# Attention heads: keys stacked high over low part, logits in two full-height passes; values as the stationary side, high and low weights as the moving one

**Profile.** The page is one execution under the profiler, slowest core; times in us unless marked ns, Lnnn a source line. Parts: engine busy times, 40 slices in busy tenths (PEclk is TensorE's granted clock), DMA queues, the critical chain, the costliest instruction groups (busy, mean ns, idle before and its releaser), DMA issues.

```text
span 718.9 us, 10513 instructions; the slowest of 8 cores (706.3 to 718.9 us)
## 1 busy us (share of the span) xinstructions
PE 653.6 (91%) x3884; PEld 575.9 (80%) x3884; DVE 307.1 (43%) x552; ACT 353.3 (49%) x639; POOL 345.8 (48%) x285
## 2 busy tenths in 40 slices
PE   5899899679869799888999999999999999999894
PEld 3888788568758588767789999999989999999673
DVE  3798683347664931213122222232232232332686
ACT  3867672764436633424444445544545433344564
POOL 1100001264434553535564557656777665764773
PEclk9999998989989999999999999999999999999997
DMA  8874862333224447687954454554756534339572
GB/s 228 223 228 135 214 206 59 85 93 114 62 58 116 112 126 159 159 208 165 229 155 140 140 163 146 170 161 139 198 174 165 157 107 131 117 114 243 176 252 74
DMA packets 64421, 109.63 MB, mean 153 GB/s; under 512 B 12231, under 2 KB 17671, under 8 KB 64372
## 3 DMA queue, kind: packets, MB, share of 16 engines
q1 hardware_dynamic: 61920, 103.05, 51.2%
q0 software_dynamic: 1616, 4.69, 2.2%
q10 hardware_dynamic: 836, 1.24, 0.6%
HBM read 107.86 MB, written 6.99 MB: 160 GB/s over the span
## 4 chain that ended last, share of the span: by engine, by line
PE 66%; DVE 13%; ACT 7%; DMA 6%; issue 4%; POOL 2%; SPq 1%; DVEq 0%; ACTq 0%
PE ps L1414 22%; PE ps L1393 5%; PE ps L1395 5%; PE ps L1394 5%; DMA w_raw<-in_x_units 4%; PE ps L1363 4%; PE ps L1364 3%; PE ps L1365 3%; PE ps L1337 3%; PE ps L1338 3%; PE ps L1339 3%; DMA w_raw<-in_w_units 2%; DVE w_lo L961 2%; PE ps L1487 1%; DVE hTa_lo L978 1%
## 5 line engine op out<-in xcount | busy, mean ns | idle before, releaser
L628 POOL TENSOR_TENSOR w_lo<-w_raw,w_hi 128x512 fp32r<-128x512 f32 x221 | 292.4, 1345 | 308.9 <-ACT w_hi L696 308.1
L696 ACT ACTIVATE w_hi<-w_raw 128x512 fp32r<-128x512 f32 (+1 forms) x300 | 180.6, 623 | 191.8 <-PE ps L1395 50.4
L961 DVE TENSOR_TENSOR w_lo<-w_raw,w_hi 128x512 fp32r<-128x512 f32 x85 | 75.6, 906 | 101.0 <-ACT w_hi L696 100.8
L1414 PE MATMUL ps<-hTa_hi,w_hi 128*128 128x352 f32 (+1 forms) x352 | 96.2, 355 | 14.9 <-POOL w_lo L628 9.0
L1414 PE MATMUL ps<-hTa_lo,w_hi 128*128 128x352 f32 (+1 forms) x352 | 89.7, 336 | 0.0
L1393 PE MATMUL ps<-w_hi,hTa_hi 128*128 128x256 f32 x288 | 81.9, 284 | 0.0
L1395 PE MATMUL ps<-w_hi,hTa_lo 128*128 128x256 f32 x288 | 81.0, 281 | 0.0
L1394 PE MATMUL ps<-w_lo,hTa_hi 128*128 128x256 f32 x288 | 80.9, 281 | 0.0
L1414 PE MATMUL ps<-hTa_hi,w_lo 128*128 128x352 f32 (+1 forms) x320 | 80.6, 333 | 0.0
L1414 PEld LDWEIGHTS ps<-hTa_hi,w_hi 128*128 128x128 f32 x352 | 58.2, 195 | 21.8 <-POOL w_lo L628 8.7
L1414 PEld LDWEIGHTS ps<-hTa_lo,w_hi 128*128 128x128 f32 x352 | 59.6, 194 | 0.0
(11 more groups left out here) (268 smaller groups left out, 1225.0 us busy)
## 6 DMA issues: line engine op xcount, KB each, us to landing
w_raw<-in_w_units SPq DMA_DIRECT2D x274, 256.0 KB, 3.5
w_raw<-in_x_units SPq DMA_DIRECT2D x32, 256.0 KB, 6.3
over_h<-in_x_t SPq DMA_DIRECT2D x16, 384.0 KB, 6.0
bias_tables<-bias_rows SPq DMA_DIRECT2D x12, 320.0 KB, 7.0
over_v<-in_w_units SPq DMA_DIRECT2D x14, 256.0 KB, 4.0
tab<-bias_tables POOLq DMA_DIRECT2D x12, 256.0 KB, 3.8
over_b<-in_x_t SPq DMA_DIRECT2D x16, 128.0 KB, 6.8
bias_tables<-bias_rows SPq DMA_DIRECT2D x12, 160.0 KB, 6.6
```

The costliest lines, as they stand in the source:

```text
L628: pool.tensor_tensor(low(u), raw(u), r32(w_hi[:, u % PARTS, :]), ALU.subtract).then_inc(lo_pool, 1)
L696: act.activation(dst, src, ACT.Copy).then_inc(hi_done, 1)
L961: dve.tensor_tensor(low(u), raw(u), r32(w_hi[:, u % PARTS, :]), ALU.subtract).then_inc(lo_dve, 1)
L1414: mm = pe.matmul(out_, wt, (thi, tlo)[part], start=first and n == 0 and opens, stop=final and n == len(passes) - 1 and closes)
```

**Starting point.**

- time, median of 2 runs: 718.65 us (715.31 to 721.98)
- the profiled execution's own time: 720.67 us
- its span, slowest core (core 4): 718.9 us
- spans of the eight cores: 706.3 to 718.9 us
- granted TensorE clock, mean of core 4: 0.971
- TensorE busy: 653.6 us (91%), 3884 matmuls
- VectorE, ScalarE, GpSimd busy: 307.1, 353.3, 345.8 us
- chain that ended last, by engine: PE 66%, DVE 13%, ACT 7%, DMA 6%, issue 4%

**Reference program.**

```python
logits = jnp.einsum('bghnqc,bghnkc->bghnqk', qb.astype(jnp.float32), kb.astype(jnp.float32))
logits = logits + bias[None, None, :, None]
logits = jnp.where(mask[None, None, None], logits, NEG_INF)
mx = jnp.max(logits, axis=-1, keepdims=True)
p = jnp.exp(logits - mx)
den = jnp.sum(p, axis=-1, keepdims=True)
o = jnp.einsum('bghnqk,bghnkc->bghnqc', p, vb.astype(jnp.float32)) / den
...
logits = jnp.einsum('bshc,bmhc->bhsm', q.astype(jnp.float32), mk.astype(jnp.float32))
p = jax.nn.softmax(logits, axis=-1)
return jnp.einsum('bhsm,bmhc->bshc', p, mv.astype(jnp.float32)).astype(q.dtype)
```

**Modification.** Keys of a head, so far 64 rows in a tile of high and one of low parts, now fill 128 rows: the high part in the head's own rows, the low part in the other head's. Queries are laid out twice, high over high and low over low. Logits then are two matmuls over all 128 rows instead of three over 64; the product of the two low parts is now included. For the values the stationary side is now the value block, `[v high | v low]` (128 columns), and the moving side is the transposed weights, high and low side by side (256 columns): one matmul a block instead of two. Its result is transposed and in four parts; VectorE adds the two column halves, and one more f32 matmul by two stacked identities adds the row halves and turns the result back. The second head's turns and values come one step earlier, the step "back" two steps after the values, the last pair has one more step, and one early output unit in each section stands later. The tiles and semaphores are renamed accordingly.

```diff
-            take = (3 if g == 1 else 1, 0, 0, 4)[i] + (g == PAIR5 and i == 2)
+            take = (2 if g == 1 else 0, 0, 0, 5)[i] + (g == PAIR5 and i == 2)
...
-LAST_PAIR = {FIRST["o2"] + 3 * s // 2: s for s in range(KT - 1)}
+LAST_PAIR = {FIRST["o2"] + 3 * s // 2: s for s in range(KT)}
...
-AT_Q, AT_LOGITS, AT_TURN, AT_VALUES = 0, (2, 4), ((5, 7), (10, 12)), (9, 14)
+AT_Q, AT_LOGITS, AT_TURN, AT_VALUES, AT_BACK = 0, (2, 4), ((5, 7), (9, 11)), (9, 13), (11, 15)
...
+        def rows_of(hd):
+
+            own, other = slice(hd * DH, (hd + 1) * DH), slice((1 - hd) * DH, (2 - hd) * DH)
+            return own, other
...
-                    last = act.activation(mkT_hi[:, :, :], ps[:, MK_BANK, :].rearrange("p (j c) -> p j c", j=2), ACT.Copy)
+                    for hd in range(2):
+                        own, _ = rows_of(hd)
+                        last = act.activation(mkT[own, :, hd, :], ps[own, MK_BANK, :].rearrange("p (j c) -> p j c", j=2), ACT.Copy)
...
                 elif kind == "dk":
                     h = KEYS // 2
-                    act.wait_ge(k_scaled, 2 * j + 1)
-                    act.activation(kT_hi[:, 0:h], ps[:, DK_BANK[name], 0:h], ACT.Copy).then_inc(k_hi, 1)
-                    act.wait_ge(k_scaled, 2 * j + 2)
-                    last = act.activation(kT_hi[:, h:KEYS], ps[:, DK_BANK[name] + 1, 0:h], ACT.Copy)
+                    for q in range(2):
+                        act.wait_ge(k_scaled, 2 * j + q + 1)
+                        for hd in range(2):
+                            own, _ = rows_of(hd)
+                            last = act.activation(kT[own, hd, q * h:(q + 1) * h], ps[own, DK_BANK[name] + q, 0:h], ACT.Copy)
+                            if (q, hd) != (1, 1):
+                                last.then_inc(k_hi, 1)
...
-                    act.activation(qT_hi[:, :], ps[:, TB, 0:P], ACT.Copy, scale=-DH ** -0.5).then_inc(q_hi, 1)
+                    for hd in range(2):
+                        own, other = rows_of(hd)
+                        act.activation(qT_hi[own, hd, :], ps[own, TB, 0:P], ACT.Copy, scale=-DH ** -0.5)
+                        act.activation(qT_hi[other, hd, :], ps[own, TB, 0:P], ACT.Copy, scale=-DH ** -0.5).then_inc(q_hi, 1)
...
-                            act.activation(pT_hi[:, b0:b0 + nb, :], ps[:, TB, 0:nb * P].rearrange("p (b c) -> p b c", c=P), ACT.Copy).then_inc(p_hi, 1)
+                            act.activation(pT[:, b0:b0 + nb, 0, :], ps[:, TB, 0:nb * P].rearrange("p (b c) -> p b c", c=P), ACT.Copy).then_inc(p_hi, 1)
...
-                    last = dve.tensor_tensor(mkT_lo[:, :, :], mk2, r32(mkT_hi[:, :, :]), ALU.subtract)
+                    for hd in range(2):
+                        own, other = rows_of(hd)
+                        last = dve.tensor_tensor(mkT[other, :, hd, :], mk2[own], r32(mkT[own, :, hd, :]), ALU.subtract)
...
-                    dve.wait_ge(k_hi, j + 1)
-                    dve.tensor_tensor(kT_lo[:, 0:h], ps[:, DK_BANK[name], 0:h], r32(kT_hi[:, 0:h]), ALU.subtract)
-                    dve.wait_ge(evac_act, s)
-                    last = dve.tensor_tensor(kT_lo[:, h:KEYS], ps[:, DK_BANK[name] + 1, 0:h], r32(kT_hi[:, h:KEYS]), ALU.subtract)
+                    for q in range(2):
+                        for hd in range(2):
+                            if (q, hd) == (1, 1):
+                                dve.wait_ge(evac_act, s)
+                            else:
+                                dve.wait_ge(k_hi, 3 * j + 2 * q + hd + 1)
+                            own, other = rows_of(hd)
+                            last = dve.tensor_tensor(kT[other, hd, q * h:(q + 1) * h], ps[own, DK_BANK[name] + q, 0:h],
+                                                     r32(kT[own, hd, q * h:(q + 1) * h]), ALU.subtract)
...
-                    dve.wait_ge(q_hi, a + 1)
-                    dve.scalar_tensor_tensor(qT_lo[:, :], ps[:, TB, 0:P], -DH ** -0.5, r32(qT_hi[:, :]), ALU.mult, ALU.subtract).then_inc(q_lo, 1)
+                    for hd in range(2):
+                        own, other = rows_of(hd)
+                        dve.wait_ge(q_hi, 2 * a + hd + 1)
+                        for rows in (own, other):
+                            last = dve.scalar_tensor_tensor(qT_lo[rows, hd, :], ps[own, TB, 0:P], -DH ** -0.5, r32(qT_hi[own, hd, :]), ALU.mult, ALU.subtract)
+                        last.then_inc(q_lo, 1)
...
-                            dve.tensor_tensor(pT_lo[:, b0:b0 + nb, :], ps[:, TB, 0:nb * P].rearrange("p (b c) -> p b c", c=P),
-                                              r32(pT_hi[:, b0:b0 + nb, :]), ALU.subtract).then_inc(p_lo, 1)
+                            dve.tensor_tensor(pT[:, b0:b0 + nb, 1, :], ps[:, TB, 0:nb * P].rearrange("p (b c) -> p b c", c=P),
+                                              r32(pT[:, b0:b0 + nb, 0, :]), ALU.subtract).then_inc(p_lo, 1)
                     if k == AT_VALUES[hd]:
 
                         dve.wait_ge(exps, n + 1)
                         dve.reciprocal(arden[:, hd:hd + 1], aden[:, hd:hd + 1]).then_inc(den_done, 1)
+                        dve.wait_ge(o_done, n + 1)
+                        parts = ps[:, OB, 0:2 * P].rearrange("p (t c) -> p c t", t=2)
+                        dve.tensor_reduce(sc[:, hd, 0:P], parts, AXX, ALU.add).then_inc(o_summed, 1)
+                    if k == AT_BACK[hd]:
                         dve.wait_ge(den_done, n + 1)
                         c = (2 * g + hd) * DH + (0 if kind == "dil" else X_MEM)
-                        dve.wait_ge(o_done, n + 1)
-                        dve.tensor_scalar(mix[:, c:c + DH], ps[:, OB, DH:2 * DH], arden[:, hd:hd + 1], None, ALU.mult).then_inc(o_half, 1)
-                        dve.wait_ge(o_half, n + 1)
-                        dve.scalar_tensor_tensor(mix[:, c:c + DH], ps[:, OB, 0:DH], arden[:, hd:hd + 1], mix[:, c:c + DH], ALU.mult, ALU.add).then_inc(head_done, 1)
+                        dve.wait_ge(o_back, n + 1)
+                        dve.tensor_scalar(mix[:, c:c + DH], ps[:, OB, 2 * P:2 * P + DH], arden[:, hd:hd + 1], None, ALU.mult).then_inc(head_done, 1)
...
+                if u == FIRST["ga"]:
+                    dve.wait_ge(ident_made, 1)
+                    dve.tensor_tensor(ident2[:, :], ident[:, 0:DH], ident[:, DH:P], ALU.add).then_inc(ident2_made, 1)
...
-                        pe.wait_ge(q_lo, a + 1)
+                        pe.wait_ge(q_lo, 2 * a + hd + 1)
...
-                            khi, klo = (kT_hi[r, c:c + w], kT_lo[r, c:c + w]) if dil else (mkT_hi[r, g, :], mkT_lo[r, g, :])
-                            pe.matmul(out_, qT_hi[r, :], khi, start=True, stop=False)
-                            pe.matmul(out_, qT_hi[r, :], klo, start=False, stop=False)
-                            mm = pe.matmul(out_, qT_lo[r, :], khi, start=False, stop=True)
+                            keys = kT[:, hd, c:c + w] if dil else mkT[:, g, hd, :]
+                            pe.matmul(out_, qT_hi[:, hd, :], keys, start=True, stop=False)
+                            mm = pe.matmul(out_, qT_lo[:, hd, :], keys, start=False, stop=True)
...
-                            pe.wait_ge(q_lo, a + 1)
+                            pe.wait_ge(q_lo, 2 * a + 2)
...
-                            pe.matmul(ps[:, OB, 0:2 * DH], pT_hi[:, b, :], v, start=b == 0, stop=False)
-                            mm = pe.matmul(ps[:, OB, 0:DH], pT_lo[:, b, :], v[:, 0:DH], start=False, stop=b == nb - 1)
+                            mm = pe.matmul(ps[:, OB, 0:2 * P], v, pT[:, b, :, :].rearrange("p t c -> p (t c)"), start=b == 0, stop=b == nb - 1)
                         mm.then_inc(o_done, 1)
+                    if k == AT_BACK[hd]:
+                        pe.wait_ge(o_summed, n + 1)
+                        if n == 0:
+                            pe.wait_ge(ident2_made, 1)
+                        pe.matmul(ps[:, OB, 2 * P:2 * P + DH], sc[:, hd, 0:P], ident2[:, :], start=True, stop=True).then_inc(o_back, 1)
```

More of the change, by code:

```diff
@@ L323, in build @@
         ones = sb("ones", [P, 2])
+        ident2 = sb("ident2", [P, DH])
         wn = sb("wn", [P, 2, KT])
@@ L345, in build @@
             mTb_lo = sb("mTb_lo", [P, KT // 2, P], F32R, ph)
-        mkT_hi = sb("mkT_hi", [P, 2, MEM], F32R)
-        mkT_lo = sb("mkT_lo", [P, 2, MEM], F32R)
+        mkT = sb("mkT", [P, 2, 2, MEM], F32R)
         mvhl = sb("mvhl", [P, 2, N_MEM, 2 * DH], F32R)
@@ L394, in build @@
             sc = sb("sc", [P, 2, KB * P], F32, ph)
-            pT_hi = sb("pT_hi", [P, KB, P], F32R, ph)
-            pT_lo = sb("pT_lo", [P, KB, P], F32R, ph)
+            pT = sb("pT", [P, KB, 2, P], F32R, ph)
             tab = sb("tab", [P, 2, KEYS], F32, ph)
[L398 to L404, removed]
+            qT_hi = sb("qT_hi", [P, 2, P], F32R, ph)
+            qT_lo = sb("qT_lo", [P, 2, P], F32R, ph)
+            used = KB * N_DIL * 2 * DH + 4 * KB * P + 2 * KEYS + 4 * P
+            keep = sb("keep", [P, max(ODD, 2 * KT * (SEQ - TOK_A) + 4 * SEQ + NBLK // 2 * N_GLA * P - used)], F32, ph)
```

(10 more changed lines are left out.)

**Forecast.** The prediction took TensorE to set the pace up to 660 us: 718.65 less 6 us for the ten heads of pairs 0 to 4, plus 1 us for the last pair, gave 713.6; predicted 713.5 us, range 705 to 721.

**Outcome.** Run time went down by 0.79%.

The changed kernel takes 710.98 us (median of 43 runs, 706.30 to 763.62), the kernel before 717.79 us in the same sessions (42 runs, 711.25 to 769.36); the upper ends are runs in which one die was granted a lower clock, and the ratio leaves them out. It is 0.9921, with a 95% interval of 0.9900 to 0.9941: 5.7 us faster (0.0079 x 717.79), between 4.2 and 7.2.

What follows compares the result with a forecast made beforehand.

Steps and rivals of the forecast that it cites:

- TensorE sets the pace there: Windows from 540 to 660 us: TensorE busy for all 30.00 us, so matmul time that falls away comes off the end.
- Logits, 0.32 us less a head: Logits of a dilated head: one pass of 512 and one of 192 columns go, 0.32 us.
- Values, 0.54 us less a head: Values of a dilated head: six matmuls of 256 columns, 0.72 us, replace twelve taking 1.26 us; 0.54 us less.
- The matmul back: After a dilated head's values: the new plain f32 matmul, estimated at 0.25 us, no profile row having its form.
- Memory heads about even: The four memory heads, with two blocks instead of six, come out about even.
- As long as nothing new makes TensorE wait: Condition on the gain up to 660 us: removed matmul time shortens the kernel only if TensorE gets no new wait.
- a rival near it: Eight pairs: TensorE waits 1.5 us each for key and query copies and subtractions, 12 us lost, 725 us; no separate chance.
- The last pair gains nothing and takes 1 us more: From 660 us on: TensorE no longer full, so no gain; a longer path takes 1 us off the total gain.

**Why the total was right and four of its steps were not.**

The forecast was 713.5 us from 718.65, 5 us or 0.7% faster; measured were 0.79% (0.59 to 1.00). The sign and the size of the total held, but through errors that cancel: the logits of ten heads (3.2 us), the memory heads (1.9) and the last pair (1.9) gave some 7 us more than the sum had, and four waits that it did not have took 6.4 us. Attention is done one pair of heads at a time, threaded through the products of four key units and the output units behind them; such a stretch is called a section here, and the four between 530 and 640 us, which run at TensorE's pace, the middle sections. What set the outcome: in a middle section 2.14 us of matmul work went away, and 1.60 us came back as a new wait, because the keys are now copied in four pieces and one output unit was moved behind the last key unit; together they hold up the weights for the next section. With two pieces the wait was 0.48 us, with the unit put back 0.97. Outside the middle, the memory pairs and the last pair gained where nothing was forecast.

- **TensorE sets the pace there, so matmul time comes off the end.** Right. In the kernel before a middle section lasts 25.98 us. Take the wait at the start of its key section off three kernels that carry both halves of the change (its logits and its values), and the same number is left: 25.44 - 1.60 as changed, 24.81 - 0.97 with the output units put back, 24.31 - 0.48 with the keys copied in two pieces, 23.84, 23.84 and 23.83 us.
- **Logits, 0.32 us less a head.** This term was half of what it should have been: with the logits changed alone the section lost 1.28 us of work, 0.64 a head. 0.35 us is the third pass: three passes over all 128 rows took 1.01 us, two 0.66. 0.29 us is a cost of the old layout that the sum had overlooked, as three passes over 64 rows took 1.30 us: between 128-row and 64-row stationary tiles the next weight load isn't hidden. It was to be read in the trace before, where the first 64-row load starts 0.22 us after the load engine fell idle and no earlier than its own matmul (542.64 both), while the next load of the same height runs under the matmul before it (542.75 against 542.98); and the load of the first 128-row tile behind the group starts with its own matmul again (543.85 both). After the change the load of the first logits pass runs 0.16 us ahead of its matmul (539.95 against 540.11). "TensorE: Matmul & The Clock Gate" in the Trainium skill, section "Step-by-step: what each phase is for", says that TensorE pulls a weight load ahead of running matmuls if row groups don't conflict or the load goes to the background buffer; the loads of equal height here agree, the load at a change of height was not pulled ahead.
- **Values, 0.54 us less a head.** Right: six matmuls took 0.71 us where twelve took 1.26, and 0.12 us for 256 columns was the estimate. The matmul back cost 0.14 to 0.17 us in the middle sections, not 0.25. With the values changed alone a middle section lost 0.82 us (two heads).
- **Memory heads about even.** Wrong for the logits, right for the values: the two memory sections fell by 1.89 us together, and by 2.03 with the logits changed alone, by none with the values alone. From the product before a memory head's logits to the one behind them passed 0.75 us, and now 0.35: one pass of 256 columns is 0.12 us of the 0.40, the rest is the height again. For four heads that is 1.6 us.
- **"As long as nothing new makes TensorE wait."** This condition failed, and it is the step that cost most: a wait of 1.60 us ahead of each of four key sections, 6.4 us. Keys are now copied by ScalarE in four pieces of 64 rows, which take 1.91 us, where two pieces of 128 rows took 0.90. Those copies stand in ScalarE's order ahead of the high part of the next key section's first unit (0.63 us), on which GpSimd's low part waits (1.3 us), on which TensorE waits. With two pieces the wait was 0.48 us and the time 705.05 us (ratio to the kernel before 0.987, 0.979 to 0.996). The forecast had a rival near it: TensorE waits 1.5 us in each of eight pairs for the keys and queries that the logits need, 725 us in all. The size and the extra key copies were right, but TensorE did not wait for keys or queries: it waited for weights held up behind the copies, in four sections and not in eight, and at the section's first product, not at the logits.
- **The order of the output units** was not priced at all. Four units ahead of a key section instead of five put that section's first unit ahead of the copies in ScalarE's order; the wait then is 0.97 us, on the subtractions that still read the bank, a section 24.81 us, and the kernel 706.57 us (ratio 0.988, 0.981 to 0.995). So moving the unit cost the changed kernel 0.63 us a section. In the kernel before, with two copies, the same move costs 0.40 us a section and the time doesn't move measurably (ratio 1.002, 0.998 to 1.006). So neither the order nor the number of copies makes the wait alone.
- **The last pair gains nothing and takes 1 us more.** Not borne out: from its query transpose to the end 44.21 us after 45.06 before. The path of the keys did get longer there, as the chain that ended last shows (start, us), first in the kernel before (core 4), then in the changed one (core 1): four subtractions, each behind its copy. Short pieces of waiting are left out.

```profile
669.69 0.48 ACT kT_hi L779
670.19 0.47 DVE kT_lo L1076
...
671.07 3.57 DVE mix L1098
...
658.35 0.47 ACT kT L787
658.84 0.52 DVE kT L1095
659.37 0.53 DVE kT L1095
659.91 0.42 DVE kT L1095
660.44 0.53 DVE kT L1095
661.00 4.15 DVE mix L1116
```

  From the start of the copy to the gating behind it pass 2.65 us, 1.38 before. What made up for it wasn't isolated. The last pair's two heads lost the same kind of matmul work as the others (2.14 us in a middle section), while TensorE's waits of over 0.1 us behind its query transpose grew from 2.05 to 3.55 us (medians over the cores), which would leave 0.6 us of gain as an estimate. But the cores differ by more than that, and the granted clock from 660 to 690 us was lower, 0.94 after 1.00, so this stays open.

The pieces, after against before: 1.9 us from the memory pairs, 2.5 from the five dilated ones (0.54 to 0.60 in each of the four that end at a key section, 2.14 less 1.60; only 0.31 in the fifth, which ends in output units of the end, where TensorE waits 1.2 to 2.1 us, by core, for GpSimd's low parts, after 0 to 0.9 in the kernel before), 0.9 behind the last query transpose, 5.3 us of the 5.7 measured. With the logits changed alone the kernel is as fast, within the intervals, as with both halves (ratios 0.990 and 0.992): what the values gave in the middle sections, 0.82 us, went into the longer wait, 1.60 instead of 0.75 us. That is the moved unit and not the values: with both halves and the old order a middle section takes 24.81 us, 0.64 less than with the logits alone (25.45). These comparisons rest on the sections; the intervals of the times themselves overlap.

**What to carry to other kernels.**

Read the cost of a group of matmuls from the pitch before it to the first product after it, not from pass to pass inside it: the change of the stationary tile's height cost 0.09 us ahead of the group, 0.11 between its first two passes and 0.09 behind it, and nothing between the others. When a layout for TensorE splits an evacuation by rows, count instructions, not elements: half the rows took the same time here (459 and 466 ns), and the second half pushes back everything behind it on its engine. After such a change look first at the start of the next section, for what stands behind the longer evacuation on its engine and who waits for the bank that it reads.

**What the runs showed of the hardware.**

- Changing between 128-row and 64-row stationary tiles and back: 0.29 us for both together, at a granted clock of 1.00 (three passes over 512 and 192 columns, 1.30 against 1.01 us). The height does not change the weight load itself: 0.18 us for 64 rows, 0.19 for 128.
- Half the rows, same time. A copy of 352 columns out of PSUM by ScalarE, by line and form, then the subtraction by VectorE, in the changed kernel:

```profile
L787 ACT ACTIVATE kT<-ps 64x352 fp32r<-64x352 f32 x20 | 9.2, 459 | 2.2 <-DVE ps L1085 1.9
...
L1095 DVE TENSOR_TENSOR kT<-ps,kT 64x352 fp32r<-64x352 f32 x20 | 10.5, 523 | 0.6
```

  For 128 rows the kernel before had 466 and 525 ns. "ScalarE: Activation LUTs" in the Trainium skill, section "What ACT_TABLE_LOAD costs", gives 186 + 0.833 N ns for an activation of 128 rows and N columns with immediate scale and bias: 479 ns as an estimate for 352. The trace agrees within 5%, for 128 rows and for 64.
- A plain f32 matmul of 128x64 with a 128x128 stationary tile shows as two matmuls and took 0.14 to 0.17 us in the middle sections from its start to that of the next product.
